# The last pass's expert rows in an encoder layer: added from the bank instead of through memory

**Trace summary.** The page is one execution under the profiler, slowest core; times in us unless marked ns, Lnnn a source line. Parts: engine busy times, 40 slices in busy tenths (PEclk is TensorE's granted clock), DMA queues, the critical chain, the costliest instruction groups (busy, mean ns, idle before and its releaser), DMA issues.

```text
span 597.9 us, 8603 instructions
## 1 busy us (share of the span) xinstructions
PE 527.3 (88%) x3186; PEld 296.0 (50%) x3186; DVE 260.9 (44%) x751; ACT 163.9 (27%) x438; POOL 107.7 (18%) x144
## 2 busy tenths in 40 slices
PE   3999999979999998899999999972799999999820
PEld 3877765537777774344555555542333333333200
DVE  2332466667676745534456555327332222211104
ACT  5312254232323222123453333210111121112103
POOL 4000004142332412100000000002623122211213
PEclk9999999999999999989999999975699999999985
DMA  9924032004003003063662011967199999999738
GB/s 302 369 43 142 0 115 98 0 2 141 0 2 140 1 3 141 19 211 133 221 217 110 36 71 54 349 237 260 57 288 345 347 336 349 349 362 320 161 59 302
DMA packets 65039, 100.03 MB, mean 167 GB/s; under 512 B 10381, under 2 KB 45376, under 8 KB 64966
## 3 DMA queue, kind: packets, MB, share of 16 engines
q1 hardware_dynamic: 54968, 78.25, 37.6%
q0 software_dynamic: 4448, 13.39, 9.1%
q10 hardware_dynamic: 5582, 7.83, 3.7%
HBM read 85.01 MB, written 17.08 MB: 171 GB/s over the span
## 4 chain that ended last, share of the span: by engine, by line
PE 47%; DVE 4%; issue 4%; DMA 3%; POOL 2%; ACT 1%; ACTq 1%; DVEq 0%; SPq 0%; POOLq 0%
PE bank L946 12%; PE bank L848 10%; PE bank L967 7%; PE bank L580 3%; PE bank L793 2%; PE bank L812 2%; PE bank L776 2%; PE bank L870 2%; PE bank L930 1%; POOL slot_tokens L1284 1%; PE bank L832 1%; DMA weight_ring<-x_rows 1%; DMA x_rows<-expert_y,router_index 1%; PE bank L859 1%; DMA slot_tokens<-token_and_weight,router_index 1%
## 5 line engine op out<-in xcount | busy, mean ns | idle before, releaser
L946 PE MATMUL bank<-weight_ring,expert_xT 128*32 128x512 f32 x336 | 79.7, 600 | 0.0
L946 PE MATMUL bank<-gate_up,expert_xT 128*32 128x512 f32 x432 | 72.7, 609 | 1.3 <-ACT expert_xT L1608 0.6
L565 PE MATMUL bank<-hT,weight_ring 128*128 128x288 f32 x256 | 69.9, 410 | 0.0
L848 PE MATMUL bank<-weight_ring,mixT 128*128 128x512 f32 x128 | 60.0, 602 | 0.0
L1192 POOL TENSOR_TENSOR small<-small 128x1 f32<-128x1 f32 (+5 forms) x25 | 18.6, 752 | 202.5 <-DVE small L1682 202.4
L565 PEld LDWEIGHTS bank<-hT,weight_ring 128*128 128x128 f32 x256 | 47.0, 190 | 10.9 <-issue 0.5
L458 PE MATMUL bank<-hT,weight_ring 128*128 128x288 f32 x192 | 47.3, 407 | 0.6 <-ACT gla_v L1361 0.6
L967 PE MATMUL bank<-down,expert_hiddenT 128*32 128x512 f32 x288 | 43.6, 595 | 2.1 <-issue 1.6
L458 PEld LDWEIGHTS bank<-hT,weight_ring 128*128 128x128 f32 x192 | 36.2, 190 | 10.9 <-issue 1.1
L946 PEld LDWEIGHTS bank<-gate_up,expert_xT 128*32 128x32 f32 x432 | 20.1, 112 | 36.3 <-issue 35.6
L2157 DVE TENSOR_TENSOR expert_hidden<-bank,expert_silu 128x256 f32<-128x256 f32 x12 | 5.1, 424 | 74.3 <-ACT expert_silu L1595 74.3
(11 more groups left out here) (329 smaller groups left out, 825.4 us busy)
## 6 DMA issues: line engine op xcount, KB each, us to landing
down<-in_exp_w_down SPq DMA_DIRECT2D x12, 1024.0 KB, 13.4
weight_ring<-in_w_in SPq DMA_DIRECT2D x5, 2048.0 KB, 8.4
gate_up<-in_exp_w_gate SPq DMA_DIRECT2D x18, 512.0 KB, 9.8
gate_up<-in_exp_w_up SPq DMA_DIRECT2D x18, 512.0 KB, 10.6
weight_ring<-in_exp_w_gate SPq DMA_DIRECT2D x14, 512.0 KB, 9.3
weight_ring<-in_exp_w_up SPq DMA_DIRECT2D x14, 512.0 KB, 10.1
weight_ring<-in_w_out SPq DMA_DIRECT2D x2, 2048.0 KB, 8.1
down_ring<-in_exp_w_down SPq DMA_DIRECT2D x4, 1024.0 KB, 9.8
```

Source lines behind the costliest of these rows:

```text
L565: last = mm(o[:, 0:HALF], w[:, k, j * P:(j + 1) * P], hT[:, k, half], start=(k == 0), stop=(k == KD - 1))
L848: last = mm(bank[3][0:ROWS[i], 0:512], mixT[:, k, T0[i]:T0[i] + ROWS[i]], ring(G_WO0 + hf, 512)[:, k, :], start=(k == 0), stop=(k == KD - 1))
L946: last = mm(o[t, :], xgT[:, q % 2, k, t], w[:, k], start=(k == 0), stop=(k == KD - 1))
```

**Old kernel.**

| | before |
|---|---|
| time, median of 3 runs | 600.18 us |
| span of the profiled execution | 597.9 us |
| that execution's TensorE clock, mean granted | 0.955 |
| TensorE busy (matmul) | 527.3 us, 88% |
| VectorE busy | 260.9 us, 44% |
| ScalarE busy | 163.9 us, 27% |
| GpSimd busy | 107.7 us, 18% |
| scatter-add, issue to landing, median of the last four | 6.3 us |
| load of a full tile from the table, issue to landing | 5.0 us |
| store of a full tile of the result, issue to landing | 2.6 us |

**Task.**

```python
# x: residual after the mixers, 576 x 1024
h   = rms_norm(x, norm2_w)
g   = argmax(h @ w_rg + b_rg)                    # one of 4 groups
top = top_k((h @ w_re + b_re)[group g], 2)       # 2 of its 4 experts
hid = silu(h @ w_gate[e]) * (h @ w_up[e])        # experts of width 256
x   = x + sum(weight[e] * (hid @ w_down[e]) for e in top)
y   = rms_norm(x, final_norm_w)                  # the result
```

**Modification.** The twelfth pass's rows no longer go through the table. VectorE makes a one-hot matrix from the pass's token numbers (slot by token, for each of the five tiles); TensorE multiplies it with the scaled rows, so that each row comes out at its token's place in a bank; VectorE adds the bank to the tile of the table that lies in SBUF. SyncE loads the tiles as soon as the eleventh scatter-add has landed. The iota that the one-hots are made from grows from 96 to 128 columns. The waits for drained banks on TensorE go into the branch.

```diff
+        last_hot, _, last_hot_end = sb("last_rows_one_hot", [P, NT, P], at=e2)
...
@@ TensorE: the passes
                     expert_up(q)
+                    pe.wait_ge(S("max_count"), 1)
+                    fullest = pe.value_load(ri[0:1, 60:61], min_val=0, max_val=TOK)
                     continue
...
-            pe.wait_ge(S("max_count"), 1)
-            fullest = pe.value_load(ri[0:1, 60:61], min_val=0, max_val=TOK)
-            for key in [("xgT", PASSES - 1, 0), ("xgT", PASSES - 1, 1), ("gu", PASSES - 2), ("hT", PASSES - 2),
-                        ("hT", PASSES - 1), ("ye", PASSES - 1, 0), ("ye", PASSES - 1, 1)]:
-                drained(pe, key)
             with pe.If(fullest > CAP):
+                for key in [("xgT", PASSES - 1, 0), ("xgT", PASSES - 1, 1), ("gu", PASSES - 2), ("hT", PASSES - 2),
+                            ("hT", PASSES - 1), ("ye", PASSES - 1, 0), ("ye", PASSES - 1, 1)]:
+                    drained(pe, key)
...
+            pe.wait_ge(S("slot_one_hot"), PASSES + 1)
+            for hf in range(2):
+                drained(pe, ("ye", PASSES - 1, hf))
+            y = ye[:, (PASSES - 1) % YBUF, :]
+            for i in range(NT):
+                r = ROWS[i]
+                for hf in range(2):
+                    half = y[:, hf * 512:(hf + 1) * 512]
+                    if i < NT - 1:
+                        o = fill(("end", i, hf), (2 * i + hf) % 8)
+                        done(mm(o[:, :], last_hot[:, i, :], half, start=True, stop=True), ("end", i, hf))
+                        continue
+                    if hf == 0:
+                        o = fill(("end", i, 0), 2 * i % 8)
+                    last = mm(o[hf * DEC:(hf + 1) * DEC, :], last_hot[:, i, 0:DEC], half, start=True, stop=True)
+            done(last, ("end", NT - 1, 0))
@@ SyncE
-                if q >= 1:
+                if 1 <= q < PASSES:
                     filled(sp, ("ye", q - 1, 1))
...
-            drained(sp, ("ye", PASSES - 1, 1))
             with sp.If(fullest > CAP):
+                drained(sp, ("ye", PASSES - 1, 1))
...
-            added(sp, PASSES)
+            added(sp, PASSES - 1)
             for i in range(NT):
                 load(x_out(i), x1_d[T0[i]:T0[i] + ROWS[i], :], f"x{i}_in")
@@ GpSimd
-            for q in range(2, PASSES + 4):
+            for q in range(2, PASSES + 3):
                 if q < PASSES:
                     gather(q)
                 if q >= 4:
                     add_rows(q - 4)
...
-            added(pool, PASSES)
+            added(pool, PASSES - 1)
@@ ScalarE
-            added(act, PASSES)
+            added(act, PASSES - 1)
...
-                act.wait_ge(S(f"x{i}_in"), 48 if i < 2 else 32)
+                drained(act, ("end", i, 0))
+                if i < NT - 1:
+                    drained(act, ("end", i, 1))
                 squares(i, r, x_out(i).rearrange("p (a b) -> p a b", a=2), mixT[0:r, 0:2, 0:512], "final_sq")
@@ VectorE
+            def last_rows():
+                drained(dve, ("ids", PASSES - 1))
+                link(v.tensor_scalar(col(A_LAST, NT), col(A_TILE, NT), col(A_ID), -1.0, ALU.subtract, ALU.mult))
+                v.tensor_tensor(last_hot[:, :, :], slot_f[:, :].unsqueeze(1).broadcast_to([P, NT, P]),
+                                col(A_LAST, NT).unsqueeze(2).broadcast_to([P, NT, P]), ALU.is_equal).then_inc(S("slot_one_hot"), 1)
...
+                if q == PASSES - 2:
+                    last_rows()
                 hide(q)
...
+            def end_rows(i):
+                r = ROWS[i]
+                dve.wait_ge(S(f"x{i}_in"), 48 if i < 2 else 32)
+                for hf in range(2):
+                    x = x_out(i)[:, hf * 512:(hf + 1) * 512]
+                    if i < NT - 1:
+                        o = full(dve, ("end", i, hf))
+                        free(v.tensor_tensor(x, x, o[:, :], ALU.add), ("end", i, hf))
+                    else:
+                        o = full(dve, ("end", i, 0))
+                        ins = v.tensor_tensor(x, x, o[hf * DEC:(hf + 1) * DEC, :], ALU.add)
+                if i == NT - 1:
+                    free(ins, ("end", i, 0))
+
             dve.wait_ge(S("norm_rows_in"), 32)
+            end_rows(0)
             for i in range(NT + 1):
+                if i + 1 < NT:
+                    end_rows(i + 1)
                 if i < NT:
                     dve.wait_ge(S("final_sq"), i + 1)
```

More of the change, by code:

```diff
@@ L199, in encoder_layer @@
         before_b, _, e = sb("earlier_bf16", [P, P], BF16, at=e)
+        assert last_hot_end <= e
         tokid, _, e = sb("token_parts", [P, NT, 3], BF16, at=e)
@@ L226, in encoder_layer @@
         ri, _, _ = sb("router_index", [P, 64], I32)
-        slot_i, _, _ = sb("slot_iota_i", [P, CAP], I32)
-        slot_f, _, _ = sb("slot_iota", [P, CAP])
+        slot_f, _, _ = sb("slot_iota", [P, P])
         zmap, _, _ = sb("empty_slots", [ROUNDS * NE, CAP, 2], I32)
         dtw, _, _ = sb("dt_work", [P, 10, NT * HC])
-        rt, _, _ = sb("router", [P, 16, NT, NE])
+        rt, rt_at, _ = sb("router", [P, 16, NT, NE])
+        slot_i, _, _ = sb("slot_iota_i", [P, P], I32, at=rt_at)
         assert base + place[0] <= nc.sbuf_usable_end
@@ L241, in encoder_layer @@
         A_MAX = 186
-        A_SLOT1, A_SLOT2 = 192, 200
+        A_TILE, A_LAST, A_ID = 208, 216, 224
         (R_EQ, R_OHG, R_SUB, R_TMP, R_SEL, R_K1, R_K2, R_L2, R_A1, R_A2, R_A, R_POS, R_V, R_X, R_SLOT) = range(15)
@@ L1018, in _ @@
                     last.then_inc(S("more_down"), 1)
+                pe.wait_ge(S("more_y"), MORE)
             pe.nop()
+            pe.wait_ge(S("slot_one_hot"), PASSES + 1)
[14 more added lines that the diff above has]
+            done(last, ("end", NT - 1, 0))
         @block.sync
@@ L1184, in _ @@
             g.iota(ri[:, 48:48 + NE], pattern=[[TOK, NE]], base=0, channel_multiplier=0)
-            g.iota(slot_i[:, :], pattern=[[1, CAP]], base=0, channel_multiplier=0)
+            g.iota(slot_i[:, :], pattern=[[1, P]], base=0, channel_multiplier=0)
             g.iota(ri[:, 40:44], pattern=[[-1, 4]], base=4, channel_multiplier=0).then_inc(S("zeroed"), 1)
@@ L1963, in _ @@
                 v.memset(tokid[:, i, 1:2], float(i))
+                v.memset(col(A_TILE + i), float(P * i))
             v.memset(tokid[:, :, 2], 1.0)
@@ L2117, in slot_tokens @@
                                             in1=idp[:, q % 2, 0:1], op0=ALU.mult, op1=ALU.add))
+                if q == PASSES - 1:
+                    v.tensor_tensor(col(A_ID), idp[:, q % 2, 1:2], o[:, 0:1], ALU.add)
                 free(v.tensor_tensor(ri[:, 16 + q:17 + q], idp[:, q % 2, 1:2], o[:, 0:1], ALU.add), ("ids", q))
+            def last_rows():
[3 more added lines that the diff above has]
+                                col(A_LAST, NT).unsqueeze(2).broadcast_to([P, NT, P]), ALU.is_equal).then_inc(S("slot_one_hot"), 1)
             for n in range(AHEAD):
```

**Forecast.** TensorE bounds the kernel up to the last pass, then VectorE becomes the limit, ending 5.3 us earlier; less 1.2 us for the skipped branch, about 4 us (0.7%) are left: 596.1 us, 8 in 10 between 593.8 and 599.2.

**After the run.** Run time went down by 0.94%.

| | before | after |
|---|---|---|
| time, median | 600.15 us (4 runs) | 593.57 us (4 runs, 592.92 to 594.90) |
| ratio | | 0.9906, 95% interval 0.9888 to 0.9924 |
| span of the profiled execution | 597.9 us | 593.3 us |
| that execution's time | | 594.90 us |

The ratio is a gain of 5.6 us (4.6 to 6.7); the two medians differ by 6.6, at the upper end of that. One execution of before took 803.82 us; the ratio is made without it. The profiled execution of after is the slowest of its four runs.

What follows compares the result with a forecast made beforehand.

Steps and rivals of the forecast that it cites:

- main cause: At the kernel's end: the last scatter-add (scaling ends 573.9 us, loads issue only at 580.9) and load wait leave the chain.
- Early loads: Before the end: loads wait for the previous pass's scatter-add, down at about 569.5 us; first tile arrives near 573.2.
- The first step that failed: After the last pass: TensorE and VectorE must pass the skipped branch, costing up to 3.6 us, 1.2 taken as likely.
- The second: TensorE's added work at the end: ten products of 128x512, at 0.43 us each, never the limit.
- VectorE as the limit: From about 574.7 us: additions 6.8, norms 6.2, means with gaps about 1.5; VectorE ends at about 589.2, 5.3 earlier.
- The one-hot: Made on VectorE in an idle stretch of pass 10, claimed to be free.
- the branch term: The skipped branch that TensorE and VectorE pass with work waiting: 1.2 us taken as likely, up to 3.6.
- The other side: TensorE's jump over the skipped branch takes several microseconds more, its products then run at half clock: 601 us.

**Why the prediction was right in direction and cause, and too small in the gain.**

It said 596.1 us (593.8 to 599.2), a gain of about 4 us. The gain is 5.6 us by the ratio (4.6 to 6.7), which makes 594.5 us of the 600.18 that the forecast started from; the median itself is 593.57 us, 0.2 below the range. The direction and the main cause were right, the gain was put 1.5 us too small, and two terms of its sum were wrong. The two traces show 5.1 us of gain at the end, less 0.56 us by which the changed kernel reached it later; what the ratio (5.6) and the medians (6.6) show beyond that lies in executions that were not traced, and stays open.

**The main cause, as predicted.** The gain comes from the detour through memory that is gone. Before, 10.69 us passed from the last scaled rows (573.88) to ScalarE's first square on a result tile (584.57): the scatter-add to DRAM, 6.2 us in the chain of waits, and then the load of the tiles from the same table, of which the first was there 3.7 us after its issue at 580.89.

```profile
574.66 6.22 DMA x_rows<-expert_y,router_index
...
580.89 0.34 SPq L1026
```

After, the first addition starts 1.48 us behind the scaled rows. In return the stretch from there to the last norm is 14.06 us instead of 9.98. Net 5.1 us in the traces. With products and additions left out the two stretches took 9.76 us together, against 15.54: the detour was worth 10.9 us and the added work takes back 5.8.

**Early loads, as predicted.** The prediction let the loads start behind the eleventh scatter-add, so that the first tile arrives before it is needed. VectorE never waits for a tile in the changed kernel. With the loads issued only after the last rows were scaled, the first addition came 3.82 us after them instead of 1.48, and the kernel took 596.94 us, where the kernel before took 599.54 in 16 executions. So the early loads bring 2.4 of the 5.1 us in the traces; the other 2.7, net of the added work, come from rows that no longer go through DRAM.

**The first step that failed: "it can cost up to 3.6 us [...]; I take 1.2 as likely".** This was the price of the skipped branch, which TensorE and VectorE must pass with work waiting behind it. On TensorE it costs at most 0.25 us: that soon after the scaled rows the first product starts, and the compare and the jump come before TensorE's wait for those rows. VectorE's branch lies within the 1.48 us in which VectorE waits for the first product. With TensorE's load of the count and its waits for banks put back ahead of the branch, the start came at 0.64 us: 0.39 us more, for the compare, the jump and up to three waits that were already met. The time was 593.92 us, a difference well inside the spread of its runs. The 3.6 us was a gap in which ScalarE and GpSimd also waited for a transfer, and the transfer alone fills it: with the loads put back behind the scaled rows, VectorE got the first tile 3.7 us after its load was issued. A bound taken from a gap that has another cause says nothing of the size. The Trainium skill, page "Advanced Engine Details and Errata", section "Control Flow Timing", states about 108 ns for a compare-and-branch. The 0.39 us measured holds more than such a branch; it is over three times that figure and a third of the 1.2 us taken.

**The second: "ten products of 128x512, at 0.43 us each [...] never the limit".** A product in float32 is two records in the trace, sixteen for the eight full ones, and takes 0.86 to 0.90 us. The row from which the 0.43 was read, of the same form, had six records in 2.58 us, which are three products. The sum let VectorE's work begin 0.8 us behind the scaled rows; the first addition started at 1.48, and the chain of waits runs through TensorE for the first three tiles. With one product per tile instead of two (half of the last rows left out), the stretch from the first addition to the last norm fell from 14.06 to 12.93 us: products were a limit, for 1.1 us. The Trainium skill, page "FP8 and Floating Point Precision", section "TensorE Precision Notes", says that true FP32 takes four passes through the array. The trace agrees: 0.86 us at the granted clock 1.00 (2.4 GHz) are 2,064 cycles for 512 columns, four a column.

**VectorE as the limit.** Predicted were 14.5 us of additions, norms, means and gaps from 574.7 on. Measured were 14.06 us from the first addition: the ten additions 6.8, the five norms 6.3, and 1.0 us for what is left, where 1.5 had been allowed; 0.42 of it were waits for products and 0.34 the wait for GpSimd's last root. The one-hot took VectorE 0.83 us in pass 10 at no visible price, as predicted: the changed kernel was 0.5 us later before it and 0.56 behind it. Without the branch term the sum was 15.3 us from the scaled rows to the last norm, and 15.54 were measured. That these lie so close is luck: the additions began 0.7 us later than the sum had it, and the stretch behind took 0.4 us less. It is the 1.2 us of the branch that took the predicted gain from 5.3 to 4.1 us.

**The other side** would have been a jump of several microseconds on TensorE and then products at half clock, 601 us. Neither came: the first product started 0.25 us behind the scaled rows, and the granted clock was 1.00 from 569 to 584 us.

**What to carry to other kernels.**

Where the end of a kernel goes through memory only to put rows in place, price the way from the last producer to the first consumer (here 10.7 us), not the transfers alone, and set against it the work that has to stand in for them (5.8 us of products and additions). Before a matmul is priced from a row, count the products that the code asks for against the records of the row. A bound on a hidden cost is a price only when nothing else can explain the gap.

**What the runs showed of the hardware that was not expected.**

A 128x128 by 128x512 product in float32 is two matmul records that start 0.43 us apart at the granted clock 1.00, with two weight loads of 0.19 us. TensorE's compare and jump over a branch body that is not taken, with up to three waits that are already met, cost 0.39 us when nothing hides them. The granted clock stayed at 1.00 over a pause of 1.14 us of TensorE between the last down product and the first one-hot product; in the kernel before, with no products after the last pass, it was 0.70 on average from 573.9 to 584.5 us and 0.50 after that, and cost nothing, since TensorE had no work left.
